# Keys stored without their norm, and the norm applied as a per-partition scale of the scores' exponential

**Trace summary.** How to read it: one execution, slowest core, us unless ns; L and a number is a source line. 1 busy time by engine, 2 the same in 40 slices (tenths; PEclk the granted TensorE clock), 3 DMA queues, 4 the chain that set the end, 5 groups by cost and what they waited for, 6 DMA issues and landing times.

```text
span 1585.1 us, 27196 instructions; the slowest of 8 cores (1568.7 to 1585.1 us)
## 1 busy us (share of the span) xinstructions
PE 1538.2 (97%) x10088; PEld 930.9 (59%) x10216; DVE 632.7 (40%) x843; ACT 607.5 (38%) x988; POOL 87.4 (6%) x169
## 2 busy tenths in 40 slices
PE   6899999999999999999999999999999999999799
PEld 4655849565954765759465954765444444444344
DVE  6687541364326264451364326264312222222121
ACT  4655653444346444453444346444621111110000
POOL 0000000000000000000000000000000110001000
PEclk9999999999999999999999999999999999999999
DMA  9896550314133334330314032234545555442962
GB/s 254 201 248 159 130 89 12 60 34 73 16 54 51 49 57 73 56 63 14 60 35 73 17 55 51 49 56 74 123 77 106 105 97 105 80 76 42 204 199 103
DMA packets 42865, 138.03 MB, mean 87 GB/s; under 512 B 6897, under 2 KB 7921, under 8 KB 39537
## 3 DMA queue, kind: packets, MB, share of 16 engines
q0 software_dynamic: 23488, 85.55, 32.8%
q1 hardware_dynamic: 14496, 42.29, 8.6%
q10 hardware_dynamic: 4754, 8.45, 1.9%
HBM read 206.80 MB, written 10.49 MB: 137 GB/s over the span
## 4 chain that ended last, share of the span: by engine, by line
PE 88%; DMA 7%; DVE 2%; issue 1%; ACT 1%; ACTq 0%; SPq 0%; DVEq 0%; POOL 0%; POOLq 0%
PE p_pp L663 49%; PE p_pp L649 20%; PE p_pp L775 4%; PE p_psc L758 3%; PE p_pnd L758 3%; PE p_pnd L743 3%; DMA s_xr<-xh 2%; DMA s_rot<-s_kS 2%; DMA s_xt<-xh 2%; PE p_pS L714 2%; PE p_psc L724 1%; PE p_pS L775 1%; PE p_pnd L689 1%; DMA s_wr<-w_in 1%; PE p_psc L705 0%
## 5 line engine op out<-in xcount | busy, mean ns | idle before, releaser
L663 PE MATMUL p_pp<-s_hTo,s_wr 128*128 128x512 bf16 (+4 forms) x3474 | 740.6, 364 | 16.9 <-DVE s_qS L1032 6.2
L663 PEld LDWEIGHTS p_pp<-s_hTo,s_wr 128*128 128x128 bf16 x3552 | 334.5, 99 | 364.1 <-issue 17.6
L1032 DVE SCALAR_TENSOR_TENSOR s_kS<-p_pp,s_cst,s_rr 128x512 bf16<-128x512 f32 (+1 forms) x96 | 94.5, 984 | 241.8 <-ACT s_rr L875 241.6
L649 PE MATMUL p_pp<-s_wr,s_hTo 128*128 128x256 bf16 x1536 | 176.8, 273 | 0.2
L649 PEld LDWEIGHTS p_pp<-s_wr,s_hTo 128*128 128x128 bf16 x1536 | 160.4, 118 | 6.7
L649 PE MATMUL p_pp<-s_wr,s_hTh 128*128 128x256 bf16 x1344 | 159.9, 273 | 0.1
L663 PE MATMUL p_pp<-s_hTh,s_wr 128*128 128x512 bf16 (+1 forms) x751 | 154.3, 352 | 2.2 <-DMA s_wr<-w_in 1.2
L872 ACT ACTIVATE s_rr<-p_pS 128x512 f32<-128x512 f32 x144 | 83.5, 580 | 168.0 <-PE p_pS L714 155.9
L649 PEld LDWEIGHTS p_pp<-s_wr,s_hTh 128*128 128x128 bf16 x1344 | 145.3, 136 | 2.0
L1125 POOL DMA_DIRECT2D s_wr<-w_in x127 | 67.4, 531 | 1176.7 <-PE p_pp L663 703.8
L864 ACT ACTIVATE s_sq<-p_pp 128x512 bf16<-128x512 f32 x144 | 83.4, 579 | 82.4 <-PE p_pp L663 79.6
(11 more groups left out here) (93 smaller groups left out, 1258.7 us busy)
## 6 DMA issues: line engine op xcount, KB each, us to landing
s_wr<-w_in POOLq DMA_DIRECT2D x127, 512.0 KB, 6.2
s_xt<-xh SPq DMA_DIRECT2D x23, 1024.0 KB, 11.8
s_wr<-w_y POOLq DMA_DIRECT2D x16, 512.0 KB, 5.2
s_wo<-w_out POOLq DMA_DIRECT2D x16, 512.0 KB, 9.2
s_xr<-xh ACTq DMA_DIRECT2D x32, 256.0 KB, 8.9
out<-s_ob SPq DMA_DIRECT2D x32, 256.0 KB, 3.4
pt_spill<-s_pt SPq DMA_DIRECT2D x8, 256.0 KB, 9.5
s_pT<-pt_spill SPq DMA_DIRECT2D x1, 2048.0 KB, 10.7
```

The lines of the kernel that those rows point to most:

```text
L649: ins = t.matmul(P[:, 256 * c:256 * c + 256], lhsT=lhs(kc), rhs=wr[:, ws:ws + 2, kc, :], start=kc == 0, stop=kc == KC - 1)
L663: ins = t.matmul(P[:, 0:n], lhsT=w_ap, rhs=h[:, kc, lo:lo + n], start=kc == 0, stop=kc == KC - 1)
L1032: v.scalar_tensor_tensor(out=o_ap, in0=spread(held_in(key)[:, 0:n], q), scalar=cst[:, gcol:gcol + 1], in1=spread(rr_t[slot["rr", key]][:, ...
```

**Old kernel.**

| What | Before |
|---|---|
| median of 3 runs | 1583.81 us (1582.95 to 1587.17) |
| the profiled execution's own time | 1586.48 us |
| its span on the slowest core | 1585.1 us |
| PE busy (matmul) | 1538.2 us, 97% |
| PE weight loads (overlap the matmuls) | 930.9 us, 59% |
| VectorE busy | 632.7 us, 40% |
| ScalarE busy | 607.5 us, 38% |
| mean granted clock of TensorE, eight cores | 0.996 to 0.999 |

**Computes.**

```python
def rms_norm(x, g):
    xf = x.astype(jnp.float32)
    y = xf * lax.rsqrt(jnp.mean(xf * xf, axis=-1, keepdims=True) + NORM_EPS)
    return (y * g.astype(jnp.float32)).astype(x.dtype)
...
q = rms_norm(q.reshape(shp), q_norm_gain)       # head dimension 128
k = rms_norm(k.reshape(shp), k_norm_gain)
for g, (window, dilation) in enumerate(((128, 1), (512, 4), (2048, 16))):
    qg = partial_rope(q[:, :, g], pos)          # rotates 32 of the 128 dimensions
    kg = partial_rope(k[:, :, g], pos)
    o_g, lse_g = dilated_window_attention(qg, kg, v[:, :, g], window, dilation)
...
# inside, per block of 128 queries against the previous and the current block of keys:
s = jnp.einsum('brnqhc,brnkhc->brnhqk', qb, kk).astype(jnp.float32) * (C ** -0.5)
s = jnp.where(mask[None, None, :, None], s, -jnp.inf)
p = jnp.exp(s - logsumexp(s))
```

**Change tried.** Keys are stored as bank times gain, without the inverse root, by a two-operand VectorE instruction that no longer waits for the sums. The sums of squares of keys are formed block by block, in the arrangement that the scores read: the squares of 128 tokens are the stationary operand (strided by 4, 8 or 16 elements in groups 1 and 2) and one column of ones is the moving operand, so that one column of PSUM holds 128 tokens' sums on its partitions. One short Ln and Exp per unit turns the 9, 12 or 24 columns into scales (with the factor for the scores in the bias), and the exponential of the scores takes them as per-partition scale, in 3 or 6 instructions per batch in place of one. Group 2 keeps the squares of its first four parts in a buffer of 2048 columns until the halo is complete. The rotation's steps are put one or two quarters up to one part earlier. Queries are treated as before.

```diff
+def key_blocks(g, c):
+    if g == 0:
+        return [(0, 0, 1)] if c == 0 else [(4 * c - 3 + m, 128 * m, 1) for m in range(4)]
+    if g == 1:
+        return [(3 * r + c, r, 4) for r in range(4)]
+    return [(r, r, 16) for r in range(16)] if c == 3 else [(16 + r, r, 8) for r in range(8)]
...
-            put(i + 1, 4 if short else 2, ("nrm", key))
             g = UNITS[u][0]
+            if kind == "q":
+                put(i + 1, 4 if short else 2, ("nrm", key))
+            elif g < 2 or c in (3, 5):
+                put(i + 1, 2, ("kn", u, c))
...
                 if g == 2 and kind == "k":
-                    put(i + (1, 1, 1)[n], (2, 2, 4)[n], ("rope0",) + rope)
-                    put(i + (3, 3, 3)[n], (1, 4, 1)[n], ("rope1",) + rope)
+                    put(i + 1, 1, ("rope0",) + rope)
+                    put(i + 2, (1, 4, 1)[n], ("rope1",) + rope)
                 elif kind == "k":
-                    put(i + 1, 4 if short else 2, ("rope0",) + rope)
-                    put(i + (2, 3)[n], (4, 1)[n], ("rope1",) + rope)
+                    put(i + 1, 1, ("rope0",) + rope)
+                    put(i + 2, (1, 4)[n] if g else 1, ("rope1",) + rope)
...
+                elif what == "kn":
+                    u, c = step[1:]
+                    g = UNITS[u][0]
+                    t.wait_ge(*on("a_sq", ("qk", u, "k", c)))
+                    if c == (3 if g == 2 else 0):
+                        t.wait_ge(*sums_read(step))
+                    squares = {2: sqh if c == 3 else sq}.get(g)
+                    if g < 2:
+                        squares = sq_t[slot["sq", ("qk", u, "k", c)]]
+                    for n, c0, dist in key_blocks(g, c):
+                        ins = t.matmul(pS[:, n:n + 1], lhsT=squares[:, c0:c0 + 127 * dist + 1:dist], rhs=ones[:, 0:1],
+                                       start=True, stop=True)
+                    ins.then_inc(*up("ps", step))
...
-                    a.activation(out=E_t[slot["E", step]][:], in_=psc_t[slot["psc", step]][:], func=AF.Exp,
-                                 scale=SQ128).then_inc(*up("a_E", step))
+                    if b == 0:
+                        a.wait_ge(*on("a_rr", ("kn", u)))
+                    for e0, n, blk in batch(u, b)[1]:
+                        ins = a.activation(out=E_t[slot["E", step]][:, e0:e0 + n], in_=psc_t[slot["psc", step]][:, e0:e0 + n],
+                                           func=AF.Exp, scale=kn_t[u % 2][:, blk:blk + 1])
+                    ins.then_inc(*up("a_E", step))
+                elif what == "kn" and step[2] == last_kn(UNITS[step[1]][0]):
+                    u = step[1]
+                    n = (9, 12, 24)[UNITS[u][0]]
+                    K = kn_t[u % 2][:, 0:n]
...
+                    a.activation(out=K, in_=pS[:, 0:n], func=AF.Ln, bias=float(128 * EPS)).then_inc(*up("a_rr", ("ln", step)))
+                    a.wait_ge(*on("a_rr", ("ln", step)))
+                    a.activation(out=K, in_=K, func=AF.Exp, scale=-0.5,
+                                 bias=float(np.log(SQ128))).then_inc(*up("a_rr", ("kn", u)))
...
+                elif what == "end" and step[1][0] == "qk" and step[1][2] == "k":
...
+                    v.wait_ge(*on("a_sq", key))
+                    v.tensor_scalar_mul(out=o_ap, in0=spread(held_in(key)[:, 0:n], q),
+                                        scalar1=cst[:, C_KG:C_KG + 1]).then_inc(*up("v_ks", key))
                 elif what == "nrm":
...
                     v.scalar_tensor_tensor(out=o_ap, in0=spread(held_in(key)[:, 0:n], q), scalar=cst[:, C_QG:C_QG + 1],
```

More of the change, by code:

```diff
@@ L98, in cut_needs, with last_kn @@
     return {0: (1, 2), 1: (2, 2), 2: (3, 3, 5)}[g][c]
+def key_blocks(g, c):
[4 more added lines that the diff above has]
+    return [(r, r, 16) for r in range(16)] if c == 3 else [(16 + r, r, 8) for r in range(8)]
+def last_kn(g):
+    return 5 if g == 2 else 2
 def order():
@@ L275, with far_keys @@
 RING = {"pp": 3, "psc": 2, "pnd": 2, "rr": 2, "sq": 2, "E": 3, "pt": 2, "rot": 2}
+def far_keys(key):
+    return key[0] == "qk" and UNITS[key[1]][0] == 2 and key[2] == "k" and key[3] < 4
 def taken(step):
@@ L285, in taken @@
     if what == "end" and step[1][0] == "qk":
-        return [("sq", step[1])]
+        return [] if far_keys(step[1]) else [("sq", step[1])]
     if what == "nrm":
@@ L314, in emptied @@
     if ring == "sq":
-        return "ps", key
+        if key[2] == "q":
+            return "ps", key
+        return "ps", ("kn", key[1], 5 if UNITS[key[1]][0] == 2 else key[3])
     if ring == "E":
@@ L418, in build_program @@
         halfb = place("halfb", [128, 32], F32)
-        sq_t = [place(f"sq{i}", [128, 512], BF16) for i in range(2)]
+        sq = place("sq", [128, 1024], BF16)
+        sq_t = [sq[:, 512 * i:512 * i + 512] for i in range(2)]
+        sqh = place("sqh", [128, THALO], BF16, at=aT_at + 6 * TOWN * 2)
         rr_t = [place(f"rr{i}", [128, 512], F32) for i in range(2)]
@@ L456, in build_program @@
         rot_t[0] = zB.put("rot0", [64, 1024], BF16)
+        kn_t = [zB.put(f"kn{i}", [128, 24], F32) for i in range(2)]
         vS_t = [vS1, vS2]
@@ L568, in batch @@
                     pv.append((qq * 128, [(vs[:, i, :], e0, 0, 128), (vs[:, i + 1, :], e0 + 128, 0, 128)]))
-                return sc, MASK["A" if b == 0 else "B"], pv
+                return sc, [(0, 128, 2 * b), (128, 256, 2 * b + 1), (384, 128, 2 * b + 2)], MASK["A" if b == 0 else "B"], pv
             if g == 1:
@@ L578, in batch @@
                     pv.append((qq * 128, [(vs[:, 3 * b + qq, :], e0, 0, 128), (vs[:, 3 * b + qq + 1, :], e0 + 128, 0, 128)]))
-                return sc, MASK["A"], pv
+                return sc, [(0, 128, 3 * b), (128, 256, 3 * b + 1), (384, 128, 3 * b + 2)], MASK["A"], pv
             ksh = ks[:, 0:2048].rearrange("p (r l) -> p r l", r=16)
@@ L582, in batch @@
             qs3 = qs[:, 0:1024].rearrange("p (r l j) -> p r j l", r=8, j=2)
+            blocks = []
             for pq in range(2):
                 pi, e0 = b + 4 * pq, pq * 256
+                blocks += [(e0, 64, pi), (e0 + 64, 64, pi + 8), (e0 + 128, 128, 16 + pi)]
                 sc.append((ksh[:, pi, :], qs3[:, pi, 0, :], e0, 64))
@@ L589, in batch @@
                                      (vs[:, pi + 8, :], e0 + 64, 128, 64)]))
-            return sc, MASK["C"], pv
+            return sc, blocks, MASK["C"], pv
         def sums(u, b, bank_ap):
@@ L711, in pe_program @@
                     t.wait_ge(*on("a_sq", key))
-                    if nrm_before[key]:
-                        t.wait_ge(*on("a_rr", ("ln", nrm_before[key])))
+                    t.wait_ge(*sums_read(step))
                     t.matmul(pS[:, 0:n], lhsT=ones[:], rhs=sq_t[slot["sq", key]][:, 0:n], start=True,
                              stop=True).then_inc(*up("ps", key))
+                elif what == "kn":
[3 more added lines that the diff above has]
+                    if c == (3 if g == 2 else 0):
+                        t.wait_ge(*sums_read(step))
+                    squares = {2: sqh if c == 3 else sq}.get(g)
[5 more added lines that the diff above has]
+                    ins.then_inc(*up("ps", step))
                 elif what == "s":
@@ L733, in pe_program @@
                     E = E_t[slot["E", ("s", u, b)]]
-                    for c0, jobs in batch(u, b)[2]:
+                    for c0, jobs in batch(u, b)[3]:
                         for of_ones in range(2):
@@ L777, in pe_program, with sums_read @@
                     ins.then_inc(*up("o", n))
-        normed = [s[1] for s in steps if s[0] == "nrm"]
-        nrm_before = {k: (normed[i - 1] if i else None) for i, k in enumerate(normed)}
+        sum_steps = [s for s in steps if s[0] == "nrm" or (s[0] == "kn" and s[2] == last_kn(UNITS[s[1]][0]))]
+        first_sums = on("v_one", "ones")
+        def sums_read(step):
+            if step[0] == "kn":
+                step = ("kn", step[1], last_kn(UNITS[step[1]][0]))
+            i = sum_steps.index(step)
+            return on("a_rr", ("ln", sum_steps[i - 1])) if i else first_sums
         def act_program(a):
@@ L861, in act_program @@
                     a.wait_ge(*on("pp", key))
-                    if free("sq", key):
-                        a.wait_ge(*free("sq", key))
-                    a.activation(out=sq_t[slot["sq", key]][:, 0:n], in_=held_in(key)[:, 0:n],
+                    if far_keys(key):
+                        u, i = key[1], key[3]
+                        if i == 0:
+                            far = [v for v in range(u) if UNITS[v][0] == 2]
+                            if far:
+                                a.wait_ge(*on("ps", ("kn", far[-1], 3)))
+                            else:
+                                a.wait_ge(*on("sc", ("map", 7, 1)))
+                                a.wait_ge(*on("v_pt", ("map", 7, 1)))
+                        o_ap = sqh[:, 512 * i:512 * i + 512]
+                    else:
+                        if free("sq", key):
```

(42 more changed lines are left out.)

**Outcome.** About level: a run takes 0.44% more time than it did.

The changed kernel is slower. Its median is 1593.52 us against 1585.37 us for the kernel before, and the ratio is 1.0044 with a 95% interval of 1.0027 to 1.0060. A second comparison gave 1.0046 (1.0025 to 1.0067). Some executions of either kernel are slower by some per cent, with a lower granted clock on one half of the chip or both; every ratio here compares the undisturbed executions alone, so it need not be the quotient of the medians.

A forecast was written before the change was run, and what follows sets the result against it. TensorE was taken to bound the attention stage: 18 us added against 19.8 us removed, about 2 us gained, perhaps 1 us more from waits. The forecast was 1581 us, range 1573 to 1590 us.

The forecast's parts named there:

- That the earlier rotation is off the path: Attention stage: TensorE bounds it, its waits for VectorE's stores sum to only 6.2 us, so moving the rotation earlier does not count.
- The splitting of the exponential has slack: Exponential of the scores in several pieces: at least three quarters of a projection precede each batch's product, so no cost.
- Removed, 19.8 us: TensorE: 96 sums of squares of keys go, 88 of 512 columns (19.4 us) and 8 of 128; about 19.8 us.
- Added, 18 us: TensorE: 360 one-column matmuls with own weight loads; 6 us for groups 0 and 1, likeliest 12 us for group 2.
- The exchange of sums: TensorE: 18 us of one-column matmuls added against 19.8 us of sums removed, about 2 us gained.
- Perhaps 1 us more from the waits: TensorE's waits for VectorE's stores, 6.2 us in sum: perhaps 1 us more gained there.
- The strongest way to the other side: Group 2's strided loads not overlapped, at their full 136 ns: about 14 us more than the forecast 12, giving 1595 us.

**Why the prediction was wrong.**

The main cause of the slower time is the order in VectorE's queue: the change moves the keys' rotation of the undilated group ahead of the mask of a score batch, the rotation waits for its copy (4.5 us in the case that was followed), and TensorE waits for the mask, up to 2.9 us at a time, three or four times on each core, 8.1 us per core in the mean. With only that rotation put back, the changed kernel took 1582.94 us, which is 0.9974 (0.9963 to 0.9985) of the kernel before instead of 1.0046, and the waits for masks fell from 8 us per core to none. With one exponential per batch in place of three or six (the keys' norm left out), but the rotation left early, the time stayed at 1.0043 and the waits at 7.0 us. In the kernel before, moving that rotation ahead was enough to bring 9.8 us of such waits; the whole took 1.0333 times as long, since stores that free PSUM banks stood behind the rotation too, and TensorE waited 31.6 us per core for them.

Point by point, as the prediction put it:

- **That the earlier rotation is off the path.** This is the step that failed. It was taken from TensorE's waits in the kernel before, 6.2 us, which say only that VectorE was in time in the old order. VectorE was idle for 60% of the span, and that was read as slack. But it works in order: in the case that was followed it did nothing for 4.5 us before the rotation, while the mask behind it had had its input for 3.9 us. The diff gives the rotation's new place and the kernel the step of the scores; the prediction did not write out which comes first in the queue. The sum of idle time would not have told it: over eight cores the idle time before rotations went from 54.7 to 127.9 us with the change, and was still 112.8 us when the rotation was put back and the waits for masks were gone.
- **"The splitting of the exponential has slack, since each batch has at least three quarters of a projection before its product."** Nearly right. The split costs two or three waits of up to 0.8 us per core, where the quarter is one of a 128-token part and lasts 0.23 us, not 0.86 us.
- **Removed, 19.8 us.** Right to within half a microsecond. One sum of 512 columns takes 0.216 us from its start to the next matmul's. With waits left out, the cores with full records have 29.8 us of sums before, and the 48 of the queries are 10.4 us in the run with the rotation put back: 19.4 us are gone.
- **Added, 18 us.** Right in size: the 360 one-column matmuls take 16.4 us, added up from each stream's first start to the next matmul's start. A stream of four contiguous blocks takes 103 ns and one of four with stride 4 about 130 ns, 26 and 32 ns for each; one of eight with stride 8 takes 469 ns and one of sixteen with stride 16 takes 954 ns, 59 and 60 ns for each. Of the estimates, 40 to 80 ns for the strides of 8 and 16 holds (the 192 take 11.4 us, 12 were forecast), and 30 to 40 ns for the others is a little high for contiguous blocks (the 168 take 5.0 us, 6 were forecast). The Trainium skill, page "SBUF — State Buffer", section "Door 1: The DMA port swizzle", says that SBUF has 16-byte lines and needs at least two accesses in a line for full bandwidth. By that, a bf16 stride of 4 should cost little and a stride of 8 more, and the trace agrees: 32 ns and 59 ns, against 26 ns at stride 1. The page also names 8 bf16 elements as how far one can stride for free; a stride of 8 itself is not free here. The exchange of sums gains 3 us, a little more than forecast.
- **"Perhaps 1 us more from the waits" for VectorE's stores.** Undersized. With the rotation put back, TensorE's waits for those stores fall from 4.0 us per core to 0.2 us; in the change as it stands, to 1.3 us.
- **The strongest way to the other side** was said to be strided loads that are not overlapped, at 1595 us. The time came out near that by another way: the 192 strided loads take 59 to 60 ns each, not 136 ns.

The sum for the attention stage, means over eight cores: the sums give 3 us back; the waits for PSUM banks, with all that ends them, fall by 2.5 us; the waits before products with the values, for masked exponentials and for the running sums `s_ND` that must be updated before a PSUM bank is free, add 10.4 us, counted from start to start; the scores' waits add half a microsecond. The granted clock adds the rest: behind some of these waits TensorE runs at 0.50 for a stretch. The kernel before has 4 such stretches in the stage over its eight cores, the changed one 11, the one with the rotation put back 1. All 11 began within 1 us of the end of a wait of 2.0 to 2.9 us for a masked exponential. One that was followed cost 1.7 us (3.84 us for work that takes 2.17 us in the kernel before), so that 7 more of them are by this estimate 1.5 us per core. Together that is 6.9 us, and 6.7 us were measured. With the rotation put back the stage is at 962.0 us, 4.7 us below the kernel before: 3 us from the sums, 3.8 us from the bank waits and 0.6 us from the clock, less 1.8 us of waits before products with the values, most of it from the split, and 0.7 us before scores. These five make 4.9 us.

The forecast of 1581 us was thus close to what the change is worth with that one rotation in its old place (0.9974 of 1585.37 us is 1581 us), and wrong for the change as it stands. That closeness is in part luck: 2 us from the sums and 1 us from the bank waits were forecast, where 3 and 3.8 us were measured, and the waits before products and scores, which were put at nothing, took 2.5 us back. Which of the places that the rotation could take in the new pipeline would be best was not tried, nor was the copy's issue moved away from the weight load.

**What to carry to other kernels.**

When a change moves steps in a shared order, write out each engine's queue around the place where they land, and ask of every moved instruction what it waits for and what now stands behind it. Idle time of an in-order engine is slack only for what is ready: an instruction that waits for a copy should stand behind everything whose inputs are already there and for which another engine waits. And when a change that mixes arithmetic and order comes out the wrong way, put the order back alone before giving up the arithmetic: here the place of one rotation was worth 0.7% and changed the sign.

**What the runs showed of the hardware.**

- **A small copy issued beside a large load lands late.** In the changed kernel's core 3 the copies of at most 32 KB into `rot` that were issued between 1 us ahead of a weight load of 512 KB and 2.5 us behind it (46 of them) took 4.3 us from issue to landing in the median and up to 8.6 us; those issued 5.5 us or more behind one (48) took 2.0 us, at most 3.7 us. On the other seven cores the medians are 4.3 to 4.5 us and 1.9 to 2.0 us. In the kernel before only 16 copies on core 3 fell into the first class, with 4.8 us in the median. The Trainium skill, page "DMA: Bandwidth & Descriptors", section on queues, rings and completion order, says that each engine goes round the queues that have work, a whole packet at a time. That would lengthen a small copy beside a large one; no run here separates it from other reasons. So an earlier issue need not be an earlier landing by as much.
- **The stride of a stationary operand showed where nothing long covered its load, and did not where something did**: 26 ns for each one-column matmul at stride 1, 32 ns at 4, 59 ns at 8 and 60 ns at 16 (bf16), while the values' projection with strides 8 and 16 hides them behind 256 columns, at 110 ns from start to start.
- **A wait of 2 us can cost more than 2 us.** Not every such wait is followed by the half clock (the changed kernel has 29 for masked exponentials), but 11 stretches of it lay in the changed kernel's attention stage over eight cores and 14 when it ran again. In the kernel before with the rotation moved ahead, whose waits reach 7 us, the mean granted clock of the cores was 0.981 to 0.987, against 0.996 to 0.999 in the kernel before.
